# Input and first weights loaded by quarters in turn, with VectorE rounding the first feature tile, in a two-block transformer kernel

### Which function is being tuned?

```python
def reference(x, ...):
    return second_block(first_block(x, ...), mem_2, ...)

def rms_norm(x, g):
    xf = x.astype(jnp.float32)
    y = xf * lax.rsqrt(jnp.mean(xf * xf, axis=-1, keepdims=True) + RMS_EPS)
    return (y * g).astype(x.dtype)

def first_block(x, norm_mix_pre, w_in, ...):          # x: (1, 256, 1024)
        h = rms_norm(x, norm_mix_pre[l])
        proj = h @ w_in[l]
        p_sb = proj[..., :SB_COLS]
        p_rw = proj[..., SB_COLS:SB_COLS + RW_COLS]
...
        o_sb = stick_breaking_attention(q, k, v)
        o_rw = rwkv7_time_mix(p_rw, ...)
        merged = (gates[..., :D] * (o_sb @ w_sb_out[l]) + gates[..., D:] * (o_rw @ w_rw_out[l]))
        x = x + rms_norm(merged @ w_o[l], norm_mix_post[l])
        h = rms_norm(x, norm_ffn_pre[l])
        f = (jax.nn.silu(h @ w_ffn_gate[l]) * (h @ w_ffn_up[l])) @ w_ffn_down[l]
        x = x + rms_norm(f, norm_ffn_post[l])

def second_block(x, mem, ...):
        x = x + hybrid_mixer(rms_norm_2(x, g_mix), ...)           # dilated attention and short convolution
        x = x + memory_cross_attention(rms_norm_2(x, g_xattn), rms_norm_2(mem, g_mem), ...)
        x = x + squared_relu_mlp(rms_norm_2(x, g_mlp), w_up, w_down)
    return rms_norm_2(x, g_final)
```

### What does the change do?

x is loaded in four quarters of its columns (256 each) in place of two halves, and each quarter but the last is followed in the queue by a quarter of unit 0, then the next quarter of x. TensorE transposes two feature tiles per quarter; the next quarter's transposes now stand between the products with whi and those with wlo of each quarter of unit 0, where before the second half of x was transposed ahead of quarter 1. VectorE rounds feature tile 0, and ScalarE, which did so, now first rounds the quarter of the weights and then feature tile 1. ScalarE's queue issues the parameters ahead of the identity. The dilated attention and the memory attention use semaphores that the first attention or each other already use, with counts moved up, in place of semaphores of their own; the events and the order of each engine's instructions there stay the same.

```diff
@@ -387,7 +387,7 @@
         @block.sync
         def _(sp):
             def load_rows(c):
-                h = slice(512 * c, 512 * c + 512)
+                h = slice(256 * c, 256 * c + 256)
                 sp.dma_start(xres[:, :, h], A["x"][0, :, h].rearrange("(t p) n -> p t n", p=P)).then_inc(sem(f"x_loaded{c}"), 16)
 
             load_rows(0)
...
@@ -401,8 +401,8 @@
                     for q in range(4):
                         sp.dma_start(raw[0][:, q * EARLY[0]:(q + 1) * EARLY[0]].rearrange("p (k n) -> p k n", n=width),
                                      src[:, 2 * q:2 * q + 2]).then_inc(sem(f"quarter{q}_loaded") if q < 3 else raw_loaded[0], 16)
-                        if q == 0:
-                            load_rows(1)
+                        if q < 3:
+                            load_rows(q + 1)
                     return
...
@@ -484,8 +484,6 @@
                     w = EARLY[u]
                     for part in range(UNIT // w):
                         ks = range(part * w // n, (part + 1) * w // n)
-                        if between:
-                            between(part)
                         if (part + 1) * w < UNIT:
                             pe.wait_ge(sem(f"part_hi{u}"), part + 1)
...
@@ -497,6 +495,8 @@
                                 for f in range(n // P):
                                     mm(PS[:, b * 512 + f * SEQ:b * 512 + (f + 1) * SEQ], wh[:, k, f * P:(f + 1) * P], x_[:, k, :],
                                        k == 0 and f == 0 and x_ is hi, False, skip_group_check=True)
+                        if between:
+                            between(part)
                         if (part + 1) * w < UNIT:
                             pe.wait_ge(sem(f"part_split{u}"), part + 1)
...
@@ -635,7 +635,7 @@
             pe.wait_ge(sem("ident_loaded"), 16)
             def first_rows(c):
                 pe.wait_ge(sem(f"x_loaded{c}"), 16)
-                for g in range(4 * c, 4 * c + 4):
+                for g in range(2 * c, 2 * c + 2):
                     for t in range(NT):
                         turn_in("n1", xres, t, g, first)
...
@@ -655,7 +655,7 @@
 
             def amid_first(i):
                 if i == 0:
-                    return lambda part: first_rows(1) if part == 1 else None
+                    return lambda part: first_rows(part + 1) if part < 3 else None
                 if i == 2:
...
@@ -1344,8 +1344,8 @@
                     A_(dst[:, f0 + f, :], PS[:, b * 512 + c * SEQ:b * 512 + (c + 1) * SEQ], ACT.Copy, scale=par_col(g, f)) \
                         .then_inc(norm_sem(st, "hi"), 1)
 
+            act.dma_start(par[:], A["params"]).then_inc(sem("par_loaded"), 16)
             act.dma_start(cst[:, 0:P], A["consts"][:, 0:P]).then_inc(sem("ident_loaded"), 16)
-            act.dma_start(par[:], A["params"]).then_inc(sem("par_loaded"), 16)
             nc.scalar.preload_act_table_set("sqrt_and_others")
...
@@ -1357,10 +1357,13 @@
                     .then_inc(sem("hi_done" if whole else f"part_hi{u}"), 1)
 
             for q in range(4):
-                round_T("n1", "norm_mix_pre", xh, 0, range(2 * q, 2 * q + 1 + (q > 0)), first, itself)
+                if q:
+                    round_T("n1", "norm_mix_pre", xh, 0, range(2 * q, 2 * q + 2), first, itself)
                 act.wait_ge(sem(f"quarter{q}_loaded") if q < 3 else raw_loaded[0], 16)
                 hi_part(0, q)
                 if q == 0:
+
+                    act.wait_ge(norm_sem("n1", "hi"), 1)
                     round_T("n1", "norm_mix_pre", xh, 0, range(1, 2), first, itself)
...
@@ -1821,6 +1824,9 @@
                 V.tensor_tensor(wlo[u][:, p_], raw[u][:, p_], whi[u][:, p_].bitcast(f32), ALU.subtract) \
                     .then_inc(sem("unit_split" if whole else f"part_split{u}"), 1)
 
+            dve.wait_ge(norm_sem("n1", "T"), 1)
+            V.tensor_scalar(xh[:, 0, :], PS[:, 4 * 512:4 * 512 + SEQ], par_col("norm_mix_pre", 0), None, ALU.mult) \
+                .then_inc(norm_sem("n1", "hi"), 1)
             for q in range(4):
                 rest_T("n1", "norm_mix_pre", xh, xl, 0, range(2 * q, 2 * q + 2), first, itself)
                 lo_part(0, q)
...
@@ -1177,17 +1177,17 @@
                     for e in range(2):
                         last = mm(PS[:, (2 + h % 2) * 512 + t * SEQ:(2 + h % 2) * 512 + (t + 1) * SEQ],
                                   qm[:, 2 * h + e, t * P:(t + 1) * P], km[:, 2 * h + e, :], e == 0, e == 1)
-                last.then_inc(sem("m_z"), 1)
+                last.then_inc(sem("logits"), 1)
 
             def weights_T(h):
-                pe.wait_ge(sem("m_p"), h + 1)
+                pe.wait_ge(sem("weights_scaled"), NPAIR + h + 1)
                 if h >= 2:
                     pe.wait_ge(sem("m_q"), h - 1)
                 for mt in range(NT):
                     for t in range(NT):
                         b = (4 + h % 2) * 512 + mt * SEQ + t * P
                         last = nc.tensor.transpose(PS[:, b:b + P], mp[h % 2][:, t, mt * P:(mt + 1) * P], C("ident"))
-                last.then_inc(sem("m_T"), 1)
+                last.then_inc(sem("weights_T"), 1)
 
             def outputs(h):
...
@@ -1676,22 +1679,22 @@
             row_out("n4", rs, 3)
 
             def exponents(h):
-                act.wait_ge(sem("m_max"), h + 1)
+                act.wait_ge(sem("row_max"), NPAIR + h + 1)
                 if h >= 2:
-                    act.wait_ge(sem("m_T"), h - 1)
+                    act.wait_ge(sem("weights_T"), NPAIR + h - 1)
                 for t in range(NT):
                     A_(mp[h % 2][:, t, :], PS[:, (2 + h % 2) * 512 + t * SEQ:(2 + h % 2) * 512 + (t + 1) * SEQ], ACT.Exp,
                        bias=col(MMX + 2 * h + t), scale=256 ** -0.5, accum_out=col(MSUM + 2 * h + t)) \
                         .then_inc(sem("m_exp"), 1)
...
```

More of the change, by code:

```diff
@@ L1101, in dilated_turn @@
             def dilated_turn(p_):
-                pe.wait_ge(sem("d_w"), p_ + 1)
+                pe.wait_ge(sem("weights_scaled"), p_ + 1)
                 if p_ == 0:
@@ L1108, in dilated_turn @@
                         last = nc.tensor.transpose(PS[:, o:o + P], dp[:, e, c * P:(c + 1) * P], C("ident"))
-                last.then_inc(sem("d_T"), 1)
+                last.then_inc(sem("weights_T"), 1)
             def dilated_values(p_):
-                pe.wait_ge(sem("d_q"), p_ + 1)
+                pe.wait_ge(sem("weights_out"), p_ + 1)
                 o = (6 + p_ // 2) * 512 + p_ % 2 * SEQ
@@ L1199, in outputs @@
                                   vm[:, mt, (2 * h + e) * P:(2 * h + e + 1) * P], mq[h % 2][:, mt, :], mt == 0, mt == 1)
-                last.then_inc(sem("m_o"), 1)
+                last.then_inc(sem("pair_values"), 1)
             def memory_out(i):
@@ L1603, in dilated_exp @@
             def dilated_exp(p_):
-                act.wait_ge(sem("d_max"), p_ + 1)
+                act.wait_ge(sem("row_max"), p_ + 1)
                 for t, r in enumerate((slice(0, P), slice(P, 384))):
@@ L1628, in _ @@
                     hi(FILL2[2 * p_ - 1] + RING)
-                    act.wait_ge(sem("d_T"), p_)
+                    act.wait_ge(sem("weights_T"), p_)
                     dilated_exp(p_)
@@ L1632, in _ @@
                 hi(FILL2[2 * p_] + RING)
-                act.wait_ge(sem("d_T"), p_ + 1)
+                act.wait_ge(sem("weights_T"), p_ + 1)
                 if p_:
                     act.wait_ge(sem("pair_values"), NPAIR + p_)
-                A_(dq[:], PS[:, 2 * 512:4 * 512].rearrange("p (e n) -> p e n", e=2)[:, :, 0:384], ACT.Copy).then_inc(sem("d_q"), 1)
+                A_(dq[:], PS[:, 2 * 512:4 * 512].rearrange("p (e n) -> p e n", e=2)[:, :, 0:384], ACT.Copy).then_inc(sem("weights_out"), 1)
                 fill_second(2 * p_ + 1)
@@ L1687, in weights_evac @@
             def weights_evac(h):
-                act.wait_ge(sem("m_T"), h + 1)
+                act.wait_ge(sem("weights_T"), NPAIR + h + 1)
                 if h >= 2:
-                    act.wait_ge(sem("m_o"), h - 1)
+                    act.wait_ge(sem("pair_values"), 2 * NPAIR + h - 1)
                 A_(mq[h % 2][:].rearrange("p m t -> p (m t)"), bank(4 + h % 2), ACT.Copy).then_inc(sem("m_q"), 1)
             def outputs_hi(h):
-                act.wait_ge(sem("m_o"), h + 1)
+                act.wait_ge(sem("pair_values"), 2 * NPAIR + h + 1)
                 A_(omh[:, 2 * h:2 * h + 2, :], bank(6 + h % 2).rearrange("p (e t) -> p e t", e=2), ACT.Copy) \
@@ L2256, in dilated_max @@
                     last = V.tensor_reduce(out=col(DMX + 4 * p_ + 2 * t, 2), in_=dz[:, :, r], axis=AX.X, op=ALU.max, negate=True)
-                last.then_inc(sem("d_max"), 1)
+                last.then_inc(sem("row_max"), 1)
             def dilated_weights(p_):
@@ L2264, in dilated_weights @@
                         last = V.tensor_scalar(dp[:, e, r], dp[:, e, r], col(DRL + 4 * p_ + 2 * t + e), None, ALU.mult)
-                last.then_inc(sem("d_w"), 1)
```

(7 more changed lines are left out.)

### Where does the old version spend its time?

The page is one execution under the profiler, slowest core; times in us unless marked ns, Lnnn a source line. Parts: engine busy times, 40 slices in busy tenths (PEclk is TensorE's granted clock), DMA queues, the critical chain, the costliest instruction groups (busy, mean ns, idle before and its releaser), DMA issues.

```text
span 827.1 us, 14299 instructions
## 1 busy us (share of the span) xinstructions
PE 815.8 (99%) x6012; PEld 709.5 (86%) x6012; DVE 595.4 (72%) x698; ACT 436.8 (53%) x541; POOL 3.8 (0%) x7
## 2 busy tenths in 40 slices
PE   9999999999999999999999999999999999999996
PEld 9998888889989888888889888888888888888885
DVE  5899898757787676657678668885764766667664
ACT  6645544484477545454566465555653644444442
POOL 0000010000000000000000000000000000000000
PEclk9999999999999999999999999999999999999999
DMA  9845613321864645564555644536434455555541
GB/s 302 292 154 159 198 53 106 104 103 55 328 204 153 203 162 194 180 226 159 196 177 177 207 153 149 179 131 204 153 102 153 153 204 202 177 178 180 184 146 51
DMA packets 96996, 140.42 MB, mean 170 GB/s; under 512 B 2480, under 2 KB 79536, under 8 KB 96944
## 3 DMA queue, kind: packets, MB, share of 16 engines
q1 hardware_dynamic: 96512, 139.27, 50.3%
q10 hardware_dynamic: 432, 0.39, 0.2%
HBM read 138.61 MB, written 1.05 MB: 169 GB/s over the span
## 4 chain that ended last, share of the span: by engine, by line
PE 88%; DVE 6%; ACT 3%; issue 3%; POOL 0%; ACTq 0%; POOLq 0%
PE PS L447 86%; ACT whi L1277 1%; PE PS L573 1%; DVE wlo L1780 1%; ACT st L1277 1%; DVE rw L1846 1%; DVE diff L1843 1%; DVE stg L1841 1%; PE PS L1108 0%; DVE cs L1863 0%; PE PS L720 0%; ACT xhl L1277 0%; PE PS L1189 0%; DVE krs L1869 0%; DVE rkk L1881 0%
## 5 line engine op out<-in xcount | busy, mean ns | idle before, releaser
L1780 DVE TENSOR_TENSOR wlo<-raw,whi 128x2048 fp32r<-128x2048 f32 x122 | 278.3, 2290 | 73.1 <-ACT whi L1277 72.7
L447 PE MATMUL PS<-xhl,whi 128*128 128x512 f32 (+1 forms) x1328 | 306.6, 363 | 0.9 <-ACT xhl L1277 0.7
L1277 ACT ACTIVATE whi<-raw 128x2048 fp32r<-128x2048 f32 (+1 forms) x130 | 241.3, 1859 | 89.1 <-PE PS L447 86.4
L447 PEld LDWEIGHTS PS<-xhl,whi 128*128 128x128 f32 x1328 | 229.2, 189 | 36.3 <-issue 2.8
L447 PE MATMUL PS<-xhl,wlo 128*128 128x256 f32 x1136 | 180.3, 282 | 0.1
L447 PEld LDWEIGHTS PS<-xhl,wlo 128*128 128x128 f32 x1136 | 163.7, 190 | 9.6 <-DVE wlo L1821 0.3
L447 PE MATMUL PS<-whi,fh 128*128 128x512 f32 x216 | 84.3, 391 | 0.0
L447 PE MATMUL PS<-wlo,fh 128*128 128x512 f32 x216 | 84.3, 390 | 0.0
L447 PE MATMUL PS<-whi,fl 128*128 128x512 f32 x216 | 84.0, 389 | 0.0
L1785 DVE TENSOR_TENSOR fa<-PS,fa 128x512 f32<-128x512 f32 x25 | 17.3, 692 | 62.7 <-ACT fa L1277 62.7
L447 PEld LDWEIGHTS PS<-whi,fl 128*128 128x128 f32 x216 | 40.6, 188 | 8.6
(11 more groups left out here) (338 smaller groups left out, 1035.3 us busy)
## 6 DMA issues: line engine op xcount, KB each, us to landing
raw<-in_w_in_dram SPq DMA_DIRECT2D x32, 1024.0 KB, 5.4
raw<-in_w_up_dram SPq DMA_DIRECT2D x16, 1024.0 KB, 5.5
raw<-in_w_down_dram SPq DMA_DIRECT2D x16, 1024.0 KB, 5.3
raw<-in_w_ffn_gate_dram SPq DMA_DIRECT2D x11, 1024.0 KB, 5.2
raw<-in_w_ffn_up_dram SPq DMA_DIRECT2D x11, 1024.0 KB, 5.3
raw<-in_w_ffn_down_dram SPq DMA_DIRECT2D x11, 1024.0 KB, 5.5
raw<-in_w_kv_mem_dram SPq DMA_DIRECT2D x8, 1024.0 KB, 5.4
raw<-in_w_o_dram SPq DMA_DIRECT2D x4, 1024.0 KB, 8.4
```

The costliest lines, as they stand in the source:

```text
L447: return nc.tensor.matmul(o, l, r, start=start, stop=stop, **kw)
L1277: return nc.scalar.activation(o, i, f, **kw)
L1780: V.tensor_tensor(wlo[u % RING][:], raw[u % RING][:], whi[u % RING][:].bitcast(f32), ALU.subtract) \
```

### How long did it take before?

| what | value |
|---|---|
| time, median of 3 | 830.07 us (829.02 to 830.11) |
| the profiled execution, its own time | 828.89 us |
| its span in the trace | 827.1 us |
| TensorE (PE) busy | 815.8 us, 99% |
| TensorE weight loads (PEld) busy | 709.5 us, 86% |
| VectorE (DVE) busy | 595.4 us, 72% |
| ScalarE (ACT) busy | 436.8 us, 53% |
| HBM traffic | 169 GB/s over the span |
| chain that ended last | PE 88%, DVE 6%, ACT 3%, issue 3% |

### What happened to the run time?

New time over old: 1.0032, so close to no change.

The changed kernel takes 831.89 us (median of 9, 831.52 to 833.33) against 829.08 us before (median of 9, 828.96 to 830.11). The ratio is 1.0032, 95% interval 1.0023 to 1.0040: slower, by 2.8 us between the medians. The profiled execution took 832.15 us, with a span of 830.4 us against 827.1.

What follows compares the result with a forecast made beforehand. TensorE was taken as the bound, already full in the opening. At most 0.46 us of gaps to win, about 0.27 us more transfer and 0 for semaphores gave -0.1 to +0.3 us: 829.9 us, range 828.6 to 831.2.

Steps and rivals of the forecast that it cites:

- a sum of -0.1 to +0.3 us: Whole change: net effect from the opening's gaps, the transfers of x and the semaphores, between -0.1 and +0.3 us.
- TensorE is full in the opening, so there is little to win: First 20 us: TensorE busy 18.93, at most 0.46 us of gaps behind its first instruction could go.
- The transposes can't begin sooner for an earlier quarter of x, since the turn-over products hold TensorE to 5.21 us: Opening: nine turn-over products, all kept, hold TensorE from 1.00 to 5.21 us, so earlier x starts no transposes sooner.
- A lead won in the first two units ends at the third unit (unit 2): Third unit of weights: 4 MB of transfers stay ahead, TensorE's first load has 0.06 us of slack, so a lead ends.
- x in rows of 1 KB brings the third unit 0.27 us later: Opening transfers: 1 MB of x at 349 instead of 384 GB/s takes about 0.27 us more, an estimate.
- Semaphore sharing counts 0: Shared semaphores: sharing takes away no wait that ended last, so it was counted as 0.
- The way to slower that was named: After the turn-overs: TensorE waits for data, runs 234 ns against 138 over some 5 us, about 3 us more; slower 0.08.

### Why was the prediction wrong?

No change was forecast: 829.9 us, from a sum of -0.1 to +0.3 us. The kernel became slower by 2.8 us (831.89 against 829.08 us; ratio 1.0032). The 829.9 is not the median of the three times then known, 830.07, with the sum added; on the median of nine, 829.08 us, the sum gives 829.0 to 829.4.

**The main cause: a ring of waits between TensorE and ScalarE in the first unit of weights, 2.87 us in three waits.** In the changed program TensorE transposes the tiles of the next quarter of x only behind the products with the rounded weights of this quarter. ScalarE makes the two tiles from those transposes first (0.84 us) and rounds the weights of the same quarter only then (0.63 us), though these weights have long landed (the second to fourth quarter at about 7.3, 9.0 and 10.5 us, rounded from 9.46, 12.35 and 15.23 us on). TensorE's next products need the rounded weights. So one quarter can't start before the products of the last are done and both steps on ScalarE have passed. One turn takes 2.88 us, of which TensorE's weight loads stand idle 0.96, three times.

- With the transposes moved one step ahead, and nothing else, the three waits vanished. The kernel took 829.98 us, 1.0004 of the time before (interval 0.9995 to 1.0013; the kernel before took 829.49 us beside it).
- With ScalarE rounding the weights before the tiles, and nothing else, a turn took 2.27 us and the kernel 830.52 us (829.49 beside it).
- With only the queue of x put back to halves, the three waits stayed and the kernel took 832.90 us (829.49 beside it).

The Trainium skill, "Trainium Architecture — The Big Picture", section "Inside one NeuronCore", says that each engine runs its own instruction stream and that they meet only at semaphores; its page "PSUM — Partial Sum Buffer", section "Engine vs sequencer instructions", calls ScalarE's queue strictly first in, first out. The trace agrees: the rounding of the second quarter, landed at about 7.3 us, stood behind two tiles that waited 1.59 us for transposes. The Trainium skill, "Perfetto Trace Analysis", section "Optimization Strategy", says that the same gap over and over on the engine that should be full can mean too few buffers. Here it didn't: moving the transposes one step ahead changed no buffer, only the order, and the gaps of 0.96 us went.

The account at TensorE, from the two timelines, up to its first load of unit 1 (14.09 us before, 17.33 after, 3.24 us later): the first products begin 0.10 us later (7.28 against 7.18); four transposes that stood ahead of them now stand among them, 0.46; three waits in the ring, 2.87; a wait of 0.28 for the first `wlo` is gone. That makes 3.15 of the 3.24 us. The spans of the two executions differ by 3.3 us, so all of it reached the end. From the trace of the kernel before:

```profile
7.18 1.19 PE L447 MATMUL PS<-xhl,whi 128*128 128x256 f32 x8
...
8.44 0.54 PEld L447 LDWEIGHTS PS<-xhl,wlo 128*128 128x128 f32 x4 [0.28 <-DVE wlo L1821]
...
9.02 1.04 PE L573 MATMUL PS<-cst,xres 128*128 128x128 f32 x8
...
9.44 0.84 ACT L1277 ACTIVATE xhl<-PS,par 128x256 fp32r<-128x256 f32 x2 [0.73 <-PE PS L573]
...
10.17 0.63 ACT L1277 ACTIVATE whi<-raw 128x512 fp32r<-128x512 f32 x1
...
14.09 1.99 PEld L447 LDWEIGHTS PS<-xhl,whi 128*128 128x128 f32 x16
```

And of the changed kernel:

```profile
6.21 1.31 PE L447 MATMUL PS<-one 128*128 128x128 f32 x6
...
7.28 1.20 PE L447 MATMUL PS<-xhl,whi 128*128 128x256 f32 x8
```

Point by point:

- **"TensorE is full in the opening, so there is little to win" held, and was read as if there were little to lose.** TensorE was busy 18.93 of 20 us before. This bounds what taking waits away can give. It says nothing on what a new order can add. **This is the step that failed**: the sum counted what the change removes and what the queue adds, and put the new order of the transposes at nothing. It never followed that order once around, from the transposes over ScalarE back to TensorE; the runs showed 2.87 us of waits there. The durations were in the trace of before, in the rows above: 1.19 us for eight products, 0.26 for two of the eight transposes, 0.84 for two tiles and 0.63 for a quarter of the weights on ScalarE. Added up they give an estimate of 2.9 us for a turn.
- **"The transposes can't begin sooner for an earlier quarter of x, since the turn-over products hold TensorE to 5.21 us" held.** They began at 5.30 us, against 5.10 before. Their first weight load waited 0.39 us for the identity, which the change had put behind the parameters, against 0.19 us before.
- **"A lead won in the first two units ends at the third unit (unit 2)" held.** With the transposes one step ahead and x in two halves again, TensorE was ready early, waited 0.41 us for the third unit's rest, and began it at 19.78 us against 19.87; the kernel took 829.37 us, 1.0000 of before (0.9991 to 1.0009).
- **"x in rows of 1 KB brings the third unit 0.27 us later" had the sign right and the size wrong.** With the transposes one step ahead, the rounding of the third unit began at 16.69 us with x in quarters and at 15.49 with x in halves: 1.20 us, not 0.27. Two things are seen in the traces. Two more DMA issues of 0.47 us each stood ahead of the second unit on SyncE's queue, so it was issued at 4.82 us instead of 3.83, and it then took about as long to land (8.9 us against 8.6). And the DMA moved less early on: 274 GB/s against 285 over the first 12 us, 0.13 MB, which at 349 GB/s is 0.4 us (an estimate). Quarters of x change the number of issues, their order and the length of the rows at once; no run parted them, so how the 1.20 us divides is open. In the changed kernel itself the queue cost nothing behind the first products: from there to the third unit it took 15.8 us with either queue, since TensorE was late anyway. The Trainium skill, "DMA: Bandwidth & Descriptors", section "Issuing engines are not separate DMA queues", calls the time that a sequencer spends on starting a DMA usually small beside the transfer. Here an issue took 0.47 us. That is a tenth of the 5.3 us that a quarter of the unit took from issue to landing (median), but more than half of the 0.75 us in which 256 KB move at 349 GB/s (an estimate: 262 KB over the rate of the weights alone).
- **"Semaphore sharing counts 0" held.** Those hunks alone, with the parameters issued first, took 829.44 us, 1.0004 of before (0.9994 to 1.0013).
- **The way to slower that was named, TensorE at the pace of its first products over a stretch, some 833 us, came near in number and not in kind.** (By the prediction's own rows the addition is 3.5 us, not about 3: 5 us times 234/138, less 5.) The last six turn-over products, the products of ones that pass the time, did run near that pace in the profiled execution (1.31 us against 0.83), yet the first products with weights began only 0.10 us later than before. The loss is in waits. That pace isn't the change's doing alone: in the trace with the transposes one step ahead, whose program is the same up to these six products, they took 0.83 us, and the first products with weights began at 6.75 us with four more transposes ahead of them. This difference between executions may be why the profiled executions lie 3.3 us apart and the medians 2.8; that isn't shown.

### What carries over to other kernels?

When a change moves instructions among each other on one engine, follow the new order once around all engines before adding up: from the moved instruction to its consumer, past everything that stands ahead of that consumer's next work in its own queue, and back. If the way leads back to the instruction that started it, the time of a turn is the sum of the steps, and no engine needs to be full for it to cost. Place a producer one step ahead, or let the other engine do its independent work first; and count the added issues when a first transfer is cut into smaller ones, since the transfers behind it are issued that much later. A ring can also hide a second cost: here the queue's 1.2 us came out only once the ring was open.

### What did the runs show of the hardware?

An issue of a transfer held SyncE's queue 0.45 to 0.47 us for 256 KB as for 512 KB of x, so the first loads of this kernel are spaced about 0.5 us apart by their issues. The two loads of 128 KB of the lora weights took 0.59 to 0.60 us each, so it isn't the size that sets it.

The granted clock of TensorE fell in two of the seven profiled executions to about its lower level, 1.2 of 2.4 GHz, for some 3 to 4 us, though its rows show TensorE busy throughout. With the transposes one step ahead it looked so:

```profile
60.00:62.00 2.00, 2.00 (x10) 1.40 (x8) 1.92 (x5) 0.52 (x1) 0.00 (x0) 1.00 0.53 206
62.00:64.00 2.00, 2.00 (x6) 1.59 (x6) 1.94 (x4) 2.00 (x3) 0.00 (x0) 0.58 0.01 4
64.00:66.00 2.00, 2.00 (x8) 1.61 (x8) 2.00 (x2) 2.00 (x5) 0.00 (x0) 0.56 0.03 8
66.00:68.00 2.00, 2.00 (x13) 1.74 (x12) 2.00 (x5) 1.12 (x1) 0.00 (x0) 1.00 0.44 82
```

From the products on `krs` to those on `rkk` it took 27.4 us there and 26.2 in the kernel before, whose profile has the clock at 1.00 in that stretch: 1.2 us. The execution with the queue alone put back had the same dip at 64 to 68 us (0.66 and 0.50). In both, the clock falls within about 1 us behind the eight products on `krs`, which use 8 of the 128 rows and take 2 us; the five executions without a dip ran the same products. What brings it on is open; no run tried it.

It may be why single times of one kernel lie about 1 us apart. The mean granted clock of each execution fits that in most kernels: the changed kernel took 832.89 to 833.33 us in the three executions with a mean of 0.997 and 831.52 to 832.15 in the six with 0.998 or 0.999; with the queue alone put back it was 832.90 to 833.07 in three with 0.997 and 831.70 and 831.87 in two with 0.998, so like beside like it equals the changed kernel. It doesn't fit everywhere: with the shared semaphores and the parameters first alone, two executions with 0.998 took 830.72 and 831.09 us. For this reason the experiments are also judged by the moment at which unit 2 begins, which lies ahead of the dip.
